# A new order of the mixing iterations, and a first stage in four groups of 256 tokens, in an eight-core hybrid block kernel

## Chip, cores and metric

One Trainium2 chip, all eight NeuronCores. Every core runs the same program on its own window of the sequence and writes 128 of the 1024 tokens; nothing is exchanged between cores. The metric is device time in microseconds (us) of the slowest core. TensorE does the matrix products (PE in the profile; its weight loads are PEld), ScalarE is ACT, VectorE is DVE, GpSimd is POOL, and SyncE (SP) issues most DMAs. Each engine works through its own list in order, and waits on semaphores.

## The reference

One residual block over x (1024 tokens, 1024 features, f32), in three sub-layers, each with an RMS norm before and after:

```
h = rms_norm(x, g_pre_mix);  proj = h @ w_in
p_rwkv, q, k, v, z_ga, z_gb = split(proj)
y_a = rwkv7_time_mix(p_rwkv, ...)         # 16 heads of 64, delta-rule state
y_b = chunk_attention(q, k, v, rel_bias)  # 16 heads of 64, own chunk of 64 and 8 before
mixed = sigmoid(z_ga) * (y_a @ w_branch_a) + sigmoid(z_gb) * (y_b @ w_branch_b)
x = x + rms_norm(mixed @ w_out, g_post_mix)
x = x + rms_norm(memory_cross_attention(rms_norm(x, ..), rms_norm(mem, ..)), ..)
x = x + rms_norm(swiglu_ffn(rms_norm(x, ..)), ..)
```

The time-mix state runs over the sequence: `S_t = S_{t-1} diag(w_t) - (S_{t-1} kk_t)(kk_t * a_t)^T + v_t k_t^T`, `y_t = S_t r_t`. Each core computes it over its whole window of 1024 tokens and keeps the output of its last 128.

## The kernel before, in words

**Precision.** Most large products are made from a high and a low part of both operands (`hi`, `lo` of the activations; `w_hi`, `w_lo` of a weight block), as three matrix products: high by high, low by high, high by low. A block of weights is 1024 by 128. ACT makes the high part by a copy, DVE or POOL the low part by a subtraction.

**The first stage, `norm_phase`.** It reads the window as eight tiles of 128 tokens (512 KB each), normalises the rows, turns them with PE transposes (which need the identity, a part of `consts`), and leaves `hi` and `lo` with features on partitions. For each tile ACT sums squares and takes a root (`root`), DVE forms the reciprocal and scales the rows (`scaled`). The tokens are worked on in groups (two groups of 512 before). For a group g and a tile kt of 128 features, `transpose_rows(g, kt)` writes one of four PSUM banks, ACT makes `hi` from it (`high`), DVE `lo` (`low`), and only then may that bank be written again. PE then has the first products in between: `first_product(b, g, kt)` for weight block 0 (`l0`, a low-rank projection) and block 1 (the key block of head pair 0), over seven of the eight feature tiles; the last is left to the mixing stage. SP issues the loads in one list: the x tiles, the identity with the parameters behind tile 3, block 0 behind tile 3, block 1 behind tile 4.

**The mixing stage, `mix_phase`.** Ten iterations of 18 slots. In iteration i the engines work on three things at once: the projections of head pair i (`k`, `v`, `ak`, `av`: split products, 24 matrix products of 512 or 320 columns for each quarter of a `k` or `v`; `r`, `aq`: 16 short ones each), the chunk matrices and the attention of pair i-1 (`A`, `B`, `TV`, `TB`, `TQ`, `TK`, `X32`, `D32`, `F`, `KE`, `QE`, `H`, `own...`; `sc` scores, `avT`, `pT0`, `pT1`, `out`), and the state of pair i-2, a chain of 14 steps `seq1` to `seq14`: each is four products of 64 by 64 on PE and then one DVE instruction (`state`, L1438) which the next step needs. The lists `PE_MIX`, `PE_NEXT`, `VEC_MIX` and `ACT_NEXT` say what stands in which slot; "fill" in `PE_MIX` stands for the projections that `PE_NEXT` gives to the slot. Iterations 0 and 1 leave out the state, iteration 8 (`PE_MIX_LAST_FULL`) has the gate products (`ga`, `gb`, L929) in place of projections and iteration 9 has the last pair's state.

PSUM is dealt out in five places: "0" (bank 6, the state steps), "1" (bank 7), X (4, 5), T (0, 1) and U (2, 3). A product on a place waits until the one before has been taken out (`emptied`). `sc` uses U, "0" and "1"; `av` writes "0" and "1" and ACT copies it out (L1285).

DVE also inverts 32 small triangular matrices per pair in 31 `levels` of two instructions (L1604, L1606); they are spread over the slots between the state steps, and `blocks` (L1635), which `X32` needs, comes after the last. POOL makes the low part of nearly every weight block (L831, 2.4 us each) and adds the attention mask. SP loads a weight block into one of two buffers when the low part (or the product) of the block two before it is done.

**The tail** (`tail_phase`, iteration 9's output on) is the same in both.

Of the kernel before, what the change touches and what calls it, by code (L numbers as in the profile page):

```python
# [30 lines left out]
P = 128  # L31
# [3 lines left out]
KT = D // P  # L35
NT = SEQ // P
HALF = 512
# [68 lines left out]
PE_MIX = {  # L106
    0: ["seq1", "A", "fill"],
    1: ["sc", "fill"],
    2: ["seq2", "B", "seq3", "fill"],
    3: ["seq4", "avT", "seq5", "fill"],  # L110
    4: ["seq6", "TV", "seq7", "fill"],
    5: ["seq8", "pT0", "up0", "fill0", "seq9", "fill1"],
    6: ["seq10", "pT1", "up1", "seq11", "fill"],
    7: ["seq12", "own", "out", "seq13", "fill"],
    8: ["seq14", "bon", "kk", "fill"],
# [8 lines left out]
    17: ["fill"],  # L124
}
PE_MIX_LAST_FULL = {**PE_MIX, 9: ["fill", "TB"], 10: ["TQ", "fill"], 11: ["TK", "fill"]}
# [290 lines left out]
def norm_phase(e):  # L417

    nc, d = e.nc, e.d
    with ExitStack() as ctx:  # L420
# [9 lines left out]
        bank = lambda g, kt: e.ps[(g * KT + kt) % len(free_banks)]  # L430
        cols = lambda g: slice(g * HALF, (g + 1) * HALF)
        block = ctx.enter_context(nc.Block())

        @block.sync
        def _(sp):
            for i in range(NT):
                sp.dma_start(xb[:, i], d["x_win"][i * P:(i + 1) * P, :]).then_inc(x_in[i], 16)
                if i == 3:
                    sp.dma_start(e.consts[:, 0:C_LOW], d["consts"][:, 0:C_LOW]).then_inc(par_in, 16)
                if i in (3, 4):  # L440
                    sp.dma_start(e.w_raw[:, i - 3], d["wblocks"][i - 3]).then_inc(e.w_in[i - 3], 16)
# [12 lines left out]

        @block.scalar
        def _(act):
# [35 lines left out]
        def _(vec):  # L492
# [17 lines left out]
            for i in range(4):  # L510
                scaled(i)
            low_of_block(0)
            low(0, range(KT))
            low_of_block(1)
            scaled(4)
            vec.wait_ge(e.const_in, 32)
            nc.vector.tensor_copy(ext[:, 0:511], ext[:, 511:512].broadcast_to([2 * PAIRS, 511])).then_inc(eps_then_ext_made, 1)
            nc.vector.memset(ext[:, 511 + REL:EXT], 0.0).then_inc(eps_then_ext_made, 1)
            for i in range(5, NT):
                scaled(i)  # L520
            low(1, range(KT))
# [8 lines left out]
        @block.tensor  # L530
        def _(pe):
            def transpose_rows(g, kt):
                n = g * KT + kt
                if n >= len(free_banks):
                    pe.wait_ge(lo_made, n - len(free_banks) + 1)
                for t in range(4):
                    if kt == 0:
                        pe.wait_ge(x_normed, 4 * g + t + 1)
                    last = nc.tensor.transpose(bank(g, kt)[:, t * P:(t + 1) * P], xb[:, 4 * g + t, kt * P:(kt + 1) * P], e.ident)
                last.then_inc(transposed, 1)  # L540

            def first_product(b, g, kt):

                if kt == 0:
                    pe.wait_ge(e.w_low, b + 1)
                pe.wait_ge(lo_made, g * KT + kt + 1)
                to = e.ps[(6, 4)[b] + g]
                nc.tensor.matmul(to, e.w_hi[:, b, kt], e.hi[:, kt, cols(g)], start=kt == 0, stop=False)
                nc.tensor.matmul(to, e.w_hi[:, b, kt], e.lo[:, kt, cols(g)], start=False, stop=False)
                nc.tensor.matmul(to, e.w_lo[:, b, kt], e.hi[:, kt, cols(g)], start=False, stop=False)  # L550

            pe.wait_ge(par_in, 16)
            for kt in range(4):
                transpose_rows(0, kt)
            for kt in range(KT - 1):
                first_product(0, 0, kt)
                if kt + 4 < KT:
                    transpose_rows(0, kt + 4)
            for kt in range(KT - 1):
                first_product(1, 0, kt)  # L560
            transpose_rows(1, 0)
            transpose_rows(1, 1)
            for kt in range(KT - 1):
                if kt + 2 < KT:
                    transpose_rows(1, kt + 2)
                for b in range(2):
                    first_product(b, 1, kt)


# [7 lines left out]
ACT_NEXT = {1: ["up high"], 3: ["k"], 4: ["bias"], 5: ["up0"], 6: ["up1", "sq"], 7: ["v"], 8: ["exps"], 9: ["root"], 11: ["ak"], 12: ["start", "r"], 13: ["am", "aq"], 15: ["split ak"], 17: ["av"]}  # L577
# [30 lines left out]
def mix_phase(e, mix):  # L608
# [271 lines left out]
    def _(pe):  # L880
        mm, tr = nc.tensor.matmul, nc.tensor.transpose

        def project(name, i, kts, spans):

            n = split_of(name, i)
            w_high, w_low = e.first_v if (name, i) == ("v", 0) else (whi[:, n % SPLITS], wlo[:, n % SPLITS])
            places, banks = PLACES[name], banks_of(name)
            if kts[0] == 0:
                pe.wait_ge(w_lo, n + 1)
            for kt in kts:  # L890
                for b, cols in spans:
                    to = banks[b][:, 0:cols.stop - cols.start]
                    mm(to, w_high[:, kt], e.hi[:, kt, cols], start=kt == 0, stop=False)  # L893
                    mm(to, w_high[:, kt], e.lo[:, kt, cols], start=False, stop=False)  # L894
                    last = mm(to, w_low[:, kt], e.hi[:, kt, cols], start=False, stop=kt == KT - 1)  # L895
                    if kt == KT - 1 and (len(places) > 1 or b == spans[-1][0]):
                        last.then_inc(filled[places[b] if len(places) > 1 else places[0]], 1)
# [1438 lines left out]
```

## Time and profile before

| | |
|---|---|
| runs shown | 840.84 and 940.15 us, median 890.5 us |
| profiled execution | 839.7 us |
| its span, slowest core (core 0) | 837.8 us; the others 833.8 to 837.8 us |
| PE busy | 797.7 us, 95% of the span, 8574 products |
| DVE, ACT, POOL busy | 596.5, 464.6, 115.0 us |
| granted clock, mean of core 0 | 0.999 |

The profiled execution took 1.9 us more than its span: that is what lies before the first and behind the last instruction. Its time is next to the lower of the two runs; the median lies between two runs that are 99 us apart. The page's first part gives busy time per engine; a wait is told as idle time before an instruction, with what released it. PE's busy share is high in nearly every part of the span, save the first 18 us.

### The profile page before, as it was taken

How to read it: one execution, taken by the hardware profiler on the slowest of the kernel's cores; microseconds unless marked ns; L12 is line 12 of the kernel's file. 1: busy time of each engine (PE TensorE's matmuls, PEld its weight loads, DVE VectorE, ACT ScalarE, POOL GpSimd, SP SyncE). 2: the span in 40 equal slices, each digit the busy share in tenths (PEclk: the TensorE clock that was granted, in tenths of full speed). 3: DMA queues.
4: the chain of work that ended last, by engine and by line, in shares of the span. 5: the costliest groups of instructions: out<-in, count | busy, mean ns of one | idle time of the engine just before them, and what ended most of it. 6: DMA issues, size and time to landing. Idle time of an engine off the chain costs nothing. (4 is left out here: it accounts for less than half of the span.)

```text
span 837.8 us, 20291 instructions; the slowest of 8 cores (833.8 to 837.8 us)
## 1 busy us (share of the span) xinstructions
PE 797.7 (95%) x8574; PEld 649.6 (78%) x8574; DVE 596.5 (71%) x1194; ACT 464.6 (55%) x709; POOL 115.0 (14%) x53
## 2 busy tenths in 40 slices
PE   3999999999999999999999999999999899999997
PEld 2778789779779878977977987894465578689975
DVE  3555797687689578668768957854665796489986
ACT  5665673556266356355526635723454366498875
POOL 0123212110311311211021131110015000000000
PEclk9999999999999999999999999999999999999999
DMA  8225222122132221212213211018993499989990
GB/s 260 92 82 167 74 79 90 29 91 89 53 87 75 71 68 51 91 29 89 90 53 87 79 68 58 26 66 273 332 283 120 126 296 324 314 258 326 324 335 34
DMA packets 37801, 116.01 MB, mean 138 GB/s; under 512 B 3888, under 2 KB 5056, under 8 KB 37712
## 3 DMA queue, kind: packets, MB, share of 16 engines
q1 hardware_dynamic: 31138, 101.22, 38.3%
q10 hardware_dynamic: 6574, 13.50, 5.2%
q8 instruction: 68, 1.11, 0.6%
q14 instruction: 21, 0.17, 0.1%
HBM read 114.13 MB, written 5.82 MB: 143 GB/s over the span
## 5 line engine op out<-in xcount | busy, mean ns | idle before, releaser
L893 PE MATMUL banks<-act_hi,w_hi 128*128 128x320 f32 (+1 forms) x484 | 179.0, 370 | 0.7 <-issue 0.4
L895 PE MATMUL banks<-act_hi,w_lo 128*128 128x320 f32 (+1 forms) x484 | 168.6, 348 | 0.0
L894 PE MATMUL banks<-act_lo,w_hi 128*128 128x320 f32 (+1 forms) x484 | 168.3, 348 | 0.0
L831 POOL TENSOR_TENSOR w_lo<-w_raw,w_hi 128x1024 fp32r<-128x1024 f32 x30 | 72.0, 2399 | 408.9 <-ACT w_hi L1164 408.9
L893 PEld LDWEIGHTS banks<-act_hi,w_hi 128*128 128x128 f32 x484 | 90.7, 187 | 17.2 <-issue 4.3
L895 PEld LDWEIGHTS banks<-act_hi,w_lo 128*128 128x128 f32 x484 | 90.9, 188 | 10.0
L894 PEld LDWEIGHTS banks<-act_lo,w_hi 128*128 128x128 f32 x484 | 91.0, 188 | 7.5
L1604 DVE TENSOR_TENSOR lane_products<-a_lanes,inverse_lanes 128x126 f32<-128x126 f32 (+22 forms) x248 | 80.1, 323 | 5.6
L1606 DVE TENSOR_TENSOR inverse_lanes<-inverse_lanes,lane_products 128x126 f32<-128x126 f32 (+22 forms) x248 | 63.8, 257 | 8.5
L1438 DVE SCALAR_TENSOR_TENSOR state<-banks,chunk_decay,chunk_add 128x64 f32<-128x64 f32 x112 | 31.6, 282 | 44.1 <-PE banks L920 43.1
L263 PE MATMUL banks<-unit_hi,y_hi 128*128 128x352 f32 (+1 forms) x150 | 51.3, 342 | 2.0 <-DVE unit_lo L251 0.8
L251 DVE TENSOR_TENSOR unit_lo<-ring,unit_hi 128x704 fp32r<-128x704 f32 (+3 forms) x54 | 47.7, 905 | 7.6 <-ACT unit_hi L242 6.6
L242 ACT ACTIVATE unit_hi<-ring 128x1024 fp32r<-128x1024 f32 (+1 forms) x44 | 40.2, 925 | 17.4 <-PE banks L281 7.5
L265 PE MATMUL banks<-unit_lo,y_hi 128*128 128x352 f32 (+1 forms) x150 | 49.8, 332 | 0.0
L264 PE MATMUL banks<-unit_hi,y_lo 128*128 128x352 f32 (+1 forms) x150 | 49.6, 331 | 0.0
L920 PEld LDWEIGHTS banks<-state,chunk_map 64*64 64x64 f32 x416 | 20.3, 131 | 34.4 <-issue 27.1
L1285 ACT ACTIVATE att_v<-banks 128x320 f32<-128x320 f32 x16 | 6.1, 435 | 63.8 <-PE banks L895 63.8
L251 DVE TENSOR_TENSOR unit_lo<-tail_more_units,unit_hi 128x704 fp32r<-128x704 f32 (+1 forms) x39 | 38.4, 1017 | 4.2 <-ACT unit_hi L242 3.6
L1647 DVE TENSOR_TENSOR row<-row,banks 128x1024 f32<-128x1024 f32 x8 | 9.8, 1222 | 40.9 <-PE banks L920 40.9
L242 ACT ACTIVATE unit_hi<-tail_more_units 128x704 fp32r<-128x704 f32 (+1 forms) x39 | 34.3, 896 | 5.5 <-PE banks L265 4.3
L970 PE MATMUL banks<-h_own,w_raw 128*128 128x129 f32 (+1 forms) x288 | 35.9, 277 | 1.3 <-DMA w_raw<-in_wblocks 1.3
L920 PE MATMUL banks<-state,chunk_map 64*64 64x64 f32 x416 | 34.1, 241 | 1.2 <-DVE state L1438 1.2
(362 smaller groups left out, 1739.7 us busy)
## 6 DMA issues: line engine op xcount, KB each, us to landing
w_raw<-in_wblocks SPq DMA_DIRECT2D x51, 512.0 KB, 3.8
ring<-in_units SPq DMA_DIRECT2D x24, 512.0 KB, 11.7
tail_more_units<-in_ffn_units SPq DMA_DIRECT2D x24, 352.0 KB, 11.2
tail_more_units<-in_units SPq DMA_DIRECT2D x16, 512.0 KB, 17.9
ring<-in_ffn_units SPq DMA_DIRECT2D x22, 352.0 KB, 9.5
ring<-in_mix_units SPq DMA_DIRECT2D x14, 512.0 KB, 13.1
bias<-bias_scratch ACTq DMA_DIRECT2D x8, 640.0 KB, 4.5
bias_scratch<-ext_scratch ACTq DMA_DIRECT2D x7, 640.0 KB
```

What stands on the lines that cost most here:

```text
L242: e.nc.scalar.activation(e.u_whi[k % SPLIT_RING][:, 0:width_of(u)], e.units[SLOT_OF[u]][:, 0:width_of(u)], ACT.Copy).then_inc(e.u_high, 1)
L251: made = e.nc.vector.tensor_tensor(e.u_wlo[k % SPLIT_RING][:, part], e.units[SLOT_OF[u]][:, part], e.u_whi[k % SPLIT_RING][:, part].bitcas ...
L263: e.nc.tensor.matmul(to, hi, w_high, start=kt == first, stop=False)
L264: e.nc.tensor.matmul(to, lo, w_high, start=False, stop=False)
L265: last = e.nc.tensor.matmul(to, hi, w_low, start=False, stop=kt == last_kt)
L831: tt(wlo[:, n % SPLITS], loaded(pool, *SPLIT_BLOCKS[n]), whi[:, n % SPLITS].bitcast(F32), ALU.subtract).then_inc(w_lo, 1)
L893: mm(to, w_high[:, kt], e.hi[:, kt, cols], start=kt == 0, stop=False)
L894: mm(to, w_high[:, kt], e.lo[:, kt, cols], start=False, stop=False)
L895: last = mm(to, w_low[:, kt], e.hi[:, kt, cols], start=False, stop=kt == KT - 1)
L920: one = lambda n: mm(*n, start=True, stop=True, skip_group_check=True)
L1604: tt(W, each(A_lane[:, s, s + 1:], pairs), row, ALU.mult).then_inc(inv, 1)
L1606: tt(T_lane[:, s + 1:, 0:pairs], T_lane[:, s + 1:, 0:pairs], W, ALU.subtract).then_inc(inv, 1)
```

## The change

In the first stage the groups have two tiles (256 tokens) instead of four, so that there are four. ACT's and DVE's lists put `root` and `scaled` of the next tiles between the halves of a group's `high` and `low`; PE's list has the transposes four feature tiles ahead of the products of block 0, across the border of a group, and block 1's products at a group's end. The identity and block 0 are loaded behind tile 1, block 1 behind tile 3. In the mixing stage the steps stand in other slots: `sc` behind `A`, the state from slot 2 on, the projections in fewer and longer runs. `skip_group_check` is a flag for the program's builder and issues nothing.

```diff
 PE_MIX = {
-    0: ["seq1", "A", "fill"],
-    1: ["sc", "fill"],
-    2: ["seq2", "B", "seq3", "fill"],
-    3: ["seq4", "avT", "seq5", "fill"],
-    4: ["seq6", "TV", "seq7", "fill"],
-    5: ["seq8", "pT0", "up0", "fill0", "seq9", "fill1"],
-    6: ["seq10", "pT1", "up1", "seq11", "fill"],
-    7: ["seq12", "own", "out", "seq13", "fill"],
-    8: ["seq14", "bon", "kk", "fill"],
+    0: ["A", "sc", "fill"],
+    1: [],
+    2: ["seq1", "B", "seq2", "fill"],
+    3: ["seq3", "avT", "seq4", "fill"],
+    4: ["seq5", "TV", "seq6", "fill"],
+    5: ["seq7", "pT0", "up0", "seq8", "fill"],
+    6: ["seq9", "pT1", "up1", "seq10", "fill"],
+    7: ["seq11", "own", "seq12", "out", "seq13"],
+    8: ["kk", "seq14", "bon", "fill"],
...
-    17: ["fill"],
+    17: [],
 }
-PE_MIX_LAST_FULL = {**PE_MIX, 9: ["fill", "TB"], ...}
+PE_MIX_LAST_FULL = {**PE_MIX, 1: ["fill"], 7: PE_MIX[7] + ["fill"], 9: ["fill", "TB"], ..., 17: ["fill"]}
-PE_NEXT = {n: [f"k{2 * n}", f"k{2 * n + 1}"] for n in range(4)}
-PE_NEXT.update({4 + n: [f"v{2 * n}", f"v{2 * n + 1}"] for n in range(4)})
+PE_NEXT = {2 * n: [f"k{4 * n + m}" for m in range(4)] for n in range(2)}
+PE_NEXT.update({3 + n: [f"v{2 * n}", f"v{2 * n + 1}"] for n in range(4)})
-PE_NEXT.update({14 + n: [f"av{n}"] for n in range(4)})
+PE_NEXT.update({14: ["av0"], 15: ["av1"], 16: ["av2", "av3"]})
...
+        TILES = 2
+        COLS = TILES * P
...
-                if i == 3:
+                if i == 1:
                     sp.dma_start(e.consts[:, 0:C_LOW], ...)
-                if i in (3, 4):
-                    sp.dma_start(e.w_raw[:, i - 3], ...)
+                if i in (1, 3):
+                    sp.dma_start(e.w_raw[:, i // 2], ...)
...
-            for i in range(4):
-                root(i)
+            low_kts, high_kts = range(KT // 2), range(KT // 2, KT)
+            root(0)
+            root(1)
             act.wait_ge(par_in, 16)
             high_of_block(0)
-            high(0, range(KT))
+            high(0, low_kts)
+            root(2)
+            high(0, high_kts)
+            root(3)
             high_of_block(1)
-            for i in range(4, NT):
-                root(i)
+            high(1, low_kts)
+            root(4)
+            high(1, high_kts)
+            root(5)
+            high(2, low_kts)
+            root(6)
+            high(2, high_kts)
+            root(7)
             high_of_block(2)
-            high(1, range(KT))
+            high(3, range(KT))
...                                   # DVE: scaled, low_of_block and low in the same order
-            for kt in range(KT - 1):
-                first_product(0, 0, kt)
-                if kt + 4 < KT:
-                    transpose_rows(0, kt + 4)
-            for kt in range(KT - 1):
-                first_product(1, 0, kt)
-            transpose_rows(1, 0)
-            transpose_rows(1, 1)
-            for kt in range(KT - 1):
-                if kt + 2 < KT:
-                    transpose_rows(1, kt + 2)
-                for b in range(2):
-                    first_product(b, 1, kt)
+            for g in range(NT // TILES):
+                for kt in range(KT):
+                    if kt < KT - 1:
+                        first_product(0, g, kt)
+                    if kt + ahead < KT:
+                        transpose_rows(g, kt + ahead)
+                    elif g + 1 < NT // TILES:
+                        transpose_rows(g + 1, kt + ahead - KT)
+                for kt in range(KT - 1):
+                    first_product(1, g, kt)
...
-ACT_NEXT = {... 5: ["up0"], 6: ["up1", "sq"], 7: ["v"], 8: ["exps"], ...}
+ACT_NEXT = {... 5: ["up0"], 6: ["sq", "up1", "v"], 8: ["exps"], ...}
 VEC_MIX = {
-    0: ["seq1", "rk"],
-    1: ["A", "sc"],
-    2: ["seq2", "B", "levels 1", "seq3", "levels 3"],
-    3: ["seq4", "sums", "up low", "levels 1", "seq5", "levels 4"],
-    4: ["seq6", "shift k", "seq7", "levels 4"],
-    5: ["seq8", "levels 1", "seq9", "levels 3"],
-    6: ["seq10", "scan0", "levels 1", "seq11", "levels 3"],
-    7: ["seq12", "own", "scan1", "seq13", "squares low", "levels 3"],
-    8: ["seq14", "shift v", "kk", "levels 1"],
+    0: ["rk", "A", "sc"],
+    2: ["seq1", "B", "levels 1", "seq2", "levels 3", "sums", "up low", "levels 2"],
+    3: ["seq3", "levels 1", "seq4", "levels 3"],
+    4: ["seq5", "shift k", "seq6", "levels 4"],
+    5: ["seq7", "levels 1", "seq8", "levels 3"],
+    6: ["seq9", "scan0", "levels 1", "seq10", "levels 2", "squares low"],
+    7: ["seq11", "own", "seq12", "scan1", "seq13"],
+    8: ["kk", "seq14", "shift v", "levels 3"],
     9: ["levels 4"],
-    10: ["levels 2"],
+    10: ["levels 3"],
```

## Rows read from the trace of the kernel before

**Rows 1.** Busy time by stretch, core 0: length, PE, PEld, DVE, ACT, POOL, clock, DMA share, GB/s

```profile
0.00:45.90 45.90, 29.88 (x148) 24.27 (x149) 21.73 (x37) 26.08 (x45) 2.56 (x5) 1.00 0.54 165
356.40:426.20 69.80, 69.24 (x925) 57.80 (x925) 52.43 (x115) 36.19 (x56) 12.48 (x5) 1.00 0.23 70
```

**Rows 2.** Instructions in order of time, first stage: start, duration, engine, line, idle before

```profile
7.47 1.06 ACT L463 ACTIVATE squares<-x_tok 128x1024 f32<-128x1024 f32 x1 [0.83 <-DMA x_tok<-in_x_win]
12.88 0.90 PE L539 MATMUL banks<-consts,x_tok 128*128 128x128 f32 x3 [12.88 <-DMA consts<-in_consts]
14.51 1.06 ACT L478 ACTIVATE w_hi<-w_raw 128x1024 fp32r<-128x1024 f32 x1 [0.60 <-DMA w_raw<-in_wblocks]
17.64 0.77 PE L548 MATMUL banks<-act_hi,w_hi 128*128 128x512 f32 x1
...
19.68 0.47 PE L548 MATMUL banks<-act_hi,w_hi 128*128 128x512 f32 x1
```

**Rows 3.** The same view: a tile's norm on ACT and DVE, and a high

```profile
29.01 1.04 ACT L463 ACTIVATE squares<-x_tok 128x1024 f32<-128x1024 f32 x1
30.70 0.75 DVE L497 TENSOR_SCALAR x_tok<-x_tok,stats 128x1024 f32<-128x1024 f32 x1
...
39.24 0.69 ACT L473 ACTIVATE act_hi<-banks,consts 128x512 fp32r<-128x512 f32 x1 [1.14 <-PE banks L539]
```

**Rows 4.** The same view, tail: neighbouring split products of 256 columns

```profile
702.16 0.28 PE L1854 MATMUL banks<-memory_hi,unit_hi 128*128 128x256 f32 x1
702.28 0.28 PE L1854 MATMUL banks<-memory_lo,unit_hi 128*128 128x256 f32 x1
```

**Rows 5.** Who PE waited for, whole span: us in total, times, longest

```profile
PE banks L920 <- ACT att_v L1285: 4.1, 7, 0.6
...
PE banks L929 <- DMA ring<-in_mix_units: 1.5, 1, 1.5
PE banks L970 <- DMA w_raw<-in_wblocks: 1.3, 1, 1.3
...
PE banks L548 <- DVE w_lo L507: 0.9, 1, 0.9
PE banks L548 <- DVE act_lo L502: 0.8, 1, 0.8
```

**Rows 6.** Instructions in order of time, PE around a state step, and `QE` with `H`

```profile
368.50 0.39 PE L894 MATMUL banks<-act_lo,w_hi 128*128 128x512 f32 x1
368.73 0.39 PE L895 MATMUL banks<-act_hi,w_lo 128*128 128x512 f32 x1
369.05 0.33 PE L920 MATMUL banks<-state,chunk_map 64*64 64x64 f32 x4
...
370.27 0.50 PE L893 MATMUL banks<-act_hi,w_hi 128*128 128x512 f32 x1
370.60 0.39 PE L894 MATMUL banks<-act_lo,w_hi 128*128 128x512 f32 x1
...
421.59 2.09 PE L920 MATMUL banks<-row 64*64 64x64 f32 x120
```

**Rows 7.** The same view, DVE in the same iteration

```profile
369.43 0.28 DVE L1438 SCALAR_TENSOR_TENSOR state<-banks,chunk_decay,chunk_add 128x64 f32<-128x64 f32 x1 [0.19 <-PE banks L920]
...
376.15 2.02 DVE L1604 TENSOR_TENSOR lane_products<-a_lanes,inverse_lanes 128x110 f32<-128x110 f32 x1
378.20 0.28 DVE L1606 TENSOR_TENSOR inverse_lanes<-inverse_lanes,lane_products 128x110 f32<-128x110 f32 x1
...
408.11 0.68 DVE L1643 TENSOR_SCALAR a_blocks<-banks 128x512 f32<-128x512 f32 x1
```

**Rows 8.** The same view, PE: `D32`, which needs the instruction at 408.11

```profile
409.69 1.38 PE L920 MATMUL banks<-a_blocks,inverse_blocks_T 32*32 32x32 f32 x64
```

**Rows 9.** The same view, iteration 0: the low squares on DVE, and the product on them

```profile
59.71 1.19 DVE L1479 TENSOR_TENSOR squares_low<-gates,squares_high 128x1024 fp32r<-128x1024 f32 x1
...
61.87 0.39 PE L993 MATMUL banks<-squares_high,head_ones 128*128 128x512 f32 x1
```

More of the change, by code:

```diff
@@ L123 @@
     16: ["fill", "QE", "H"],
-    17: ["fill"],
+    17: [],
 }
-PE_MIX_LAST_FULL = {**PE_MIX, 9: ["fill", "TB"], 10: ["TQ", "fill"], 11: ["TK", "fill"]}
+PE_MIX_LAST_FULL = {**PE_MIX, 1: ["fill"], 7: PE_MIX[7] + ["fill"], 9: ["fill", "TB"], 10: ["TQ", "fill"], 11: ["TK", "fill"], 17: ["fill"]}
 OF_STATE = [f"seq{n}" for n in range(1, STATE_STEPS + 1)] + ["yv", "Y"]
@@ L509, in _ @@
             nc.vector.memset(eps[:], EPS).then_inc(eps_then_ext_made, 1)
-            for i in range(4):
-                scaled(i)
+            low_kts, high_kts = range(KT // 2), range(KT // 2, KT)
+            scaled(0)
+            scaled(1)
             low_of_block(0)
-            low(0, range(KT))
+            low(0, low_kts)
+            scaled(2)
+            low(0, high_kts)
+            scaled(3)
             low_of_block(1)
+            low(1, low_kts)
             scaled(4)
+            low(1, high_kts)
+            scaled(5)
             vec.wait_ge(e.const_in, 32)
@@ L518, in _ @@
             nc.vector.memset(ext[:, 511 + REL:EXT], 0.0).then_inc(eps_then_ext_made, 1)
-            for i in range(5, NT):
-                scaled(i)
-            low(1, range(KT))
+            low(2, low_kts)
+            scaled(6)
+            low(2, high_kts)
+            scaled(7)
+            low(3, range(KT))
         @block.gpsimd
@@ L535, in transpose_rows @@
                     pe.wait_ge(lo_made, n - len(free_banks) + 1)
-                for t in range(4):
+                for t in range(TILES):
                     if kt == 0:
-                        pe.wait_ge(x_normed, 4 * g + t + 1)
-                    last = nc.tensor.transpose(bank(g, kt)[:, t * P:(t + 1) * P], xb[:, 4 * g + t, kt * P:(kt + 1) * P], e.ident)
+                        pe.wait_ge(x_normed, TILES * g + t + 1)
+                    last = nc.tensor.transpose(bank(g, kt)[:, t * P:(t + 1) * P], xb[:, TILES * g + t, kt * P:(kt + 1) * P], e.ident)
                 last.then_inc(transposed, 1)
@@ L546, in first_product @@
                 pe.wait_ge(lo_made, g * KT + kt + 1)
[L547 to L550, printed above, removed]
+                to = e.ps[(6, 4)[b] + g // 2][:, g % 2 * COLS:(g % 2 + 1) * COLS]
+                nc.tensor.matmul(to, e.w_hi[:, b, kt], e.hi[:, kt, cols(g)], start=kt == 0 and g % 2 == 0, stop=False, skip_group_check=True)
+                nc.tensor.matmul(to, e.w_hi[:, b, kt], e.lo[:, kt, cols(g)], start=False, stop=False, skip_group_check=True)
+                nc.tensor.matmul(to, e.w_lo[:, b, kt], e.hi[:, kt, cols(g)], start=False, stop=False, skip_group_check=True)
             pe.wait_ge(par_in, 16)
-            for kt in range(4):
+            ahead = len(free_banks)
+            for kt in range(ahead):
                 transpose_rows(0, kt)
-            for kt in range(KT - 1):
-                first_product(0, 0, kt)
-                if kt + 4 < KT:
-                    transpose_rows(0, kt + 4)
-            for kt in range(KT - 1):
-                first_product(1, 0, kt)
-            transpose_rows(1, 0)
-            transpose_rows(1, 1)
-            for kt in range(KT - 1):
-                if kt + 2 < KT:
-                    transpose_rows(1, kt + 2)
-                for b in range(2):
-                    first_product(b, 1, kt)
+            for g in range(NT // TILES):
[8 more added lines that the diff above has]
+                    first_product(1, g, kt)
 PRODUCTS = ["kk", "b", "bt", "kq", "kp", "kt", "rt", "rk"]
@@ L576 @@
 ACT_ATT = {1: ["exp0", "exp1"], 2: ["scale0", "scale1"], 3: ["avT"], 5: ["pT0"], 6: ["pT1"], 7: ["out"], 8: ["bon"]}
-ACT_NEXT = {1: ["up high"], 3: ["k"], 4: ["bias"], 5: ["up0"], 6: ["up1", "sq"], 7: ["v"], 8: ["exps"], 9: ["root"], 11: ["ak"], 12: ["start", "r"], 13: ["am", "aq"], 15: ["split ak"], 17: ["av"]}
+ACT_NEXT = {1: ["up high"], 3: ["k"], 4: ["bias"], 5: ["up0"], 6: ["sq", "up1", "v"], 8: ["exps"], 9: ["root"], 11: ["ak"], 12: ["start", "r"], 13: ["am", "aq"], 15: ["split ak"], 17: ["av"]}
 ACT_FIRST = {**ACT_NEXT, 0: ["l0"], 1: [], 4: ["tanh"], 5: [], 6: ["up0", "sq"], 7: ["up1", "v"], 8: ["bias"], 9: ["exps", "root"]}
@@ L892, in project @@
                     to = banks[b][:, 0:cols.stop - cols.start]
-                    mm(to, w_high[:, kt], e.hi[:, kt, cols], start=kt == 0, stop=False)
-                    mm(to, w_high[:, kt], e.lo[:, kt, cols], start=False, stop=False)
-                    last = mm(to, w_low[:, kt], e.hi[:, kt, cols], start=False, stop=kt == KT - 1)
+                    mm(to, w_high[:, kt], e.hi[:, kt, cols], start=kt == 0, stop=False, skip_group_check=True)
+                    mm(to, w_high[:, kt], e.lo[:, kt, cols], start=False, stop=False, skip_group_check=True)
+                    last = mm(to, w_low[:, kt], e.hi[:, kt, cols], start=False, stop=kt == KT - 1, skip_group_check=True)
                     if kt == KT - 1 and (len(places) > 1 or b == spans[-1][0]):
```

6 lines of the change are left out of this document (3 added, 3 removed).

## The prediction

> **What bounds the kernel.** I read busy time by stretch first. In a steady iteration of the mixing stage PE is busy 69.24 of 69.80 us while DVE has 52 and ACT 36 [rows 1]: order and length of PE's own list set the time. In the first stage PE is busy 29.88 of 45.90 us: there loads and the round through ACT and DVE count. Then the list of PE's waits [rows 5] and the order of time around single steps [rows 2, 6] say what PE's list loses. The profiled execution took 839.7 us (span 837.8); the sum is made against it. It stands with the lower of the runs shown, 51 us under their median, and no part of that distance is explained by the rows or used here.
>
> **First stage, loads.** Block 0 is used at 14.51 as it lands, behind four tiles and the identity; from the use of tile 1 at 7.47 to there two tiles, the identity and the block came, 1.6 MB in 7.0 us, 2.2 us for 512 KB [rows 2]. With two tiles fewer ahead it lands at about 14.5 - 4.4 = 10.1, the identity, which PE waited for until 12.88, at about 8. Tiles 2 and 3 move 2.2 us back, hidden by ACT's work on block 0 and the first four highs. The first product stood 3.1 us behind the block (17.64 - 14.51); with highs and lows of half the size it now starts at about 12.9, 4.7 us earlier.
>
> **First stage, PE's work.** 84 products of 512 columns become 168 of 256. Neighbours of 256 start 0.12 apart [rows 4], of 512 0.23 [rows 6]: 84 x 0.01 = 0.8 us more. The Trainium skill (TensorE: Matmul & The Clock Gate, "Back-to-back issue gap") has N/2.4 ns plus 2.5 for neighbours, by which halving costs 84 x 2.5 ns = 0.2 us; the sum goes by the rows. Products now alternate with two transposes instead of four, 14 changes more at some 0.1 each (the entry cost below): 1.2 us. Eight transposes fewer stand ahead of the first product: 0.7.
>
> **First stage, the new wait.** PE's list has `transpose_rows(g+1, 0)` right behind product 4 of block 0; it needs both new tiles normalised. The second one's `root` stands on ACT behind all eight highs of group g, of which the last needs `transpose_rows(g, 7)`. So from that transpose: 0.3 until it is done, 0.3 for the high (half of 0.69, [rows 3]), then from the squares to the scaled rows 29.01 to 31.45, 2.44 [rows 3]: 3.05 us. PE has one product step of 3 x 0.12 plus an entry, 0.45, to cover it. It waits 2.6 us, with products 5 and 6 and all seven of block 1 queued behind it, though their data is there. Three borders: 7.8 us. The waits of 0.9 and 0.8 [rows 5] go, and 0.6 of smaller gaps, which I take from 28.3 us against the work in them: 2.3. Bounds for a border: nothing, if the norms were ahead, to the whole 3.05; I take 2.6, since each link has a row.
> Sum: end at 12.9 + (45.9 - 17.6) + 0.8 + 1.2 + 0.7 - 2.3 + 7.8 = 49.4, against 45.9: **+3.5 us**.
>
> **Mixing, price of a run.** The last product before a state step takes 0.32 to the next start instead of 0.23, the first one after it 0.33 [rows 6]. A stretch of 128 by 128 products between others thus costs 0.2 beside its work. Counting the list there are 19 such stretches in an iteration, after the change 16 (k in two, v in four, av in three, `kk` one more): -0.6. `H` and `A` now follow each other without a change of shape: -0.1.
>
> **Mixing, the wait for av.** Seven times 0.6 [rows 5]: `seq1` stands behind `av3` and needs place "0", which ACT still copies out. Now `QE` and `H` (2.0 us from 421.59 to the next run, 120 products, [rows 6]) and `A` (64 such, 1.1) stand between, 3.1 us: -0.6 an iteration.
>
> **Mixing, new waits.** `seq12` comes behind `own` only. A step's DVE instruction starts 0.38 behind the step and takes 0.28 [rows 6, 7], so steps are 0.7 apart at least; `seq11` and `own` fill 0.45 (16 products of 17 ns as in the 120 of [rows 6], and the step): +0.25, and 0.05 for losing a shared slot with `A`. Bounds 0 and 0.4. On DVE ten levels are left behind slot 7, seven before: 3 x 0.6 = 1.8 us (two instructions of some 0.3, as the one at 378.20, [rows 7]); `kk` and `shift v` come earlier and the one level that POOL blocks there (as the 2.02 at 376.15, [rows 7]) is free, together 0.8. `blocks` and behind it the X32 instruction (end 408.79) come 1.0 later against PE; `D32` at 409.69 had 0.9 to spare [rows 7, 8]: +0.2. Bounds 0 and 1.1. The levels before slot 7, `scan0`, `sq` ahead of `up1` and the low squares fit by the same durations into the run ahead of their state steps (twelve products, 12 x 0.23 + 0.2 = 3.0 us), and POOL's splits and mask, which DVE needs for `sc`, keep the 5.7 us of k0 to k3. They cost nothing while those runs cover them; without cover the squares would cost the 1.2 of [rows 9].
> A full iteration: -0.6 - 0.1 - 0.6 + 0.3 + 0.2 = -0.8, six times: **-4.9**. Iteration 1 has two stretches fewer: **-0.4**.
>
> **Iteration 8.** av -0.6, two stretches and the join -0.5, `seq12` +0.3. PE waited 1.5 us for a gate unit [rows 5]; its load starts with the end of av, and the 3.1 us of `QE`, `H` and `A` and more have moved between: -1.5 (bounds 0 and -1.5). **-2.3**.
>
> **Iteration 0.** `kk` needs the low squares, which ended at 60.90, 1.0 ahead of it [rows 9]. Now `v6`, `v7` (12 x 0.23 and an entry, 2.9 us) stand ahead of `up1` and not between; DVE can be 1.1 earlier. `kk` waits 2.9 - 1.0 - 1.1 = 0.8. ACT copies v only behind `up1`, so the split and the load of `aq`, for which PE waited 1.3 [rows 5], come later by 1.4 in all: **+1.4**, bounds 0 and 2.5.
>
> **Sum.** 3.5 - 4.9 - 0.4 - 2.3 + 1.4 = -2.7, so 837 us, no change that a measurement can tell: runs of this kernel and the change can be told apart by about 2%, 17 us.
>
> **Rivals.**
> 1. *The border waits halve PE's speed.* The first product took 0.77, at 19.68 one took 0.47 [rows 2] and later ones 0.39 [rows 6], though the column shows a granted clock of 1.00 (2.4 GHz) for all of it [rows 1]. PE's slow time lasted from 12.88 at the earliest, with a pause in it, in products alone 2.0 us; half of it is lost, 1.0 to 3.4 a wait. At 1.9, thrice, it is 5.6: 842.6, slower than before. It decides from 2.7 us in all. For it: the longest wait of the list once the first stage has begun is 1.5 [rows 5], so nothing shows what one of 2.6 does. Against: the column stays at 1.00. The Trainium skill (same page, "Part 1: The HAM clock gate") holds the throttled state for the default and lets activity release it, by which these waits would bring slow products; no row here has such a wait. 0.2.
> 2. *No border waits.* If ACT's squares ran ahead, the stage ends at 41.6 and the total is 829.2. Against it is ACT's order. 0.12.
> 3. *DVE becomes the bound of the iteration.* With 52 of 69 us busy and ten late levels, `X32` or `D32` waits 1.1 instead of 0.2 in seven iterations: +6.3, 843. For it: 0.9 to spare is little [rows 7, 8]. 0.15.
> 4. *The av wait stays*, at `sc`, which needs the same places, only 3.1 us behind: +4.1, 841. 0.06.
> The forecast has 0.47. The range takes in all but the sum of two bad cases: 829 to 847. No case reaches 17 us alone: faster by over 2% 0.04, within 2% 0.92, slower 0.04.
>
> **What would show it.** First product at 12 to 13.5; three idle times of 2 to 3 us before L539's first transposes of a group, released by DVE's x_tok; mixing begins at 48.5 to 50.5. No wait for att_v; steady iterations of 69.0 us; a wait of 0.25 for DVE state in each. `kk` late in iteration 0. Products at 0.6 after the borders would prove rival 1, a start before 46 rival 2, an iteration over 69.8 rival 3. I am wrong altogether if the norms run ahead of the highs or PE's clock falls.

## The result, and the profile after

The changed kernel takes 1.0025 of the time of before, 95% interval 1.0016 to 1.0033: some 2.1 us more. That is no change by the 2% of the forecast, but the sign is the other one: 2.7 us less were forecast. The medians are 851.43 and 844.15 us with the disturbed runs in them; the ratio is free of these. The profiled execution took 841.42 us, its slowest core (core 7) 839.3; the cores of before span 833.8 to 837.8.

I cut the traces of all eight cores at the first product, at the first product of mixing, at each start of `A`, at `yT` and at the last product, and took the median core of each stretch (us):

| stretch | before | after | difference | forecast |
|---|---|---|---|---|
| mixing begins at | 44.7 (43.6 to 45.9) | 52.0 (49.4 to 53.8) | +7.3 | +3.5 |
| iteration 0 | 36.84 | 37.79 | +0.95 | +1.4 |
| 1 | 64.80 | 63.97 | -0.83 | -0.4 |
| 2 | 69.72 | 69.66 | -0.06 | -0.8 |
| 3 to 6, each | 69.64 | 68.57 | -1.07 | -0.8 |
| 7 | 69.64 | 69.89 | +0.25 | -0.8 |
| 8 | 80.95 | 79.74 | -1.2 | -2.3 |
| tail | 184.19 | 184.37 | +0.2 | 0 |

The rows, with 3 to 6 taken four times, add to +2.3. (The forecast counted six full iterations, these are 2 to 7.) Two things stand out: the first stage lost twice what was forecast, and iterations 2 and 7 lack the gain of their neighbours. The list of PE's waits, core 7 after, answers [rows 5] (us in total, times, longest):

```profile
PE banks L560 <- DVE x_tok L509: 8.6, 4, 2.5
...
PE banks L936 <- issue: 3.1, 3, 1.2
...
PE banks L986 <- DMA w_raw<-in_wblocks: 1.5, 2, 1.1
...
PE banks L1009 <- DVE squares_low L1495: 1.0, 1, 1.0
```

The waits for `att_v` and for the gate unit are gone. The three border waits, in front of the first transposes of a new group, are in the first row: 2.45, 2.45 and 2.48, with one of 1.3 for tile 1. (On four other cores the first of the three is 2.06.) "Issue" is time for which the profile knows no releaser. Now the first border in order of time, same core: start, duration, idle before.

```profile
20.71 0.47 PE L560 MATMUL banks<-consts,x_tok 128*128 128x128 f32 x1 [2.45 <-DVE x_tok L509]
20.84 0.56 PE L569 MATMUL banks<-act_hi,w_hi 128*128 128x256 f32 x1
21.20 0.41 PE L570 MATMUL banks<-act_lo,w_hi 128*128 128x256 f32 x1
21.41 0.41 PE L571 MATMUL banks<-act_hi,w_lo 128*128 128x256 f32 x1
...
24.05 0.28 PE L569 MATMUL banks<-act_hi,w_hi 128*128 128x256 f32 x1
24.17 0.28 PE L570 MATMUL banks<-act_lo,w_hi 128*128 128x256 f32 x1
```

Behind the wait a product takes 0.36 and 0.21 us to the next start, at 24.05 it takes 0.12. The columns of busy time by stretch (length, PE, PEld, DVE, ACT, POOL, clock, DMA share, GB/s) say why, in two of the five stretches of the stage:

```profile
20.00:25.00 5.00, 4.29 (x25) 4.29 (x25) 3.67 (x6) 3.21 (x6) 0.00 (x0) 0.66 0.96 296
25.00:40.00 15.00, 11.13 (x94) 10.66 (x92) 8.86 (x20) 10.19 (x25) 0.00 (x0) 1.00 0.08 25
40.00:45.00 5.00, 3.95 (x21) 3.95 (x22) 2.67 (x6) 2.81 (x6) 2.37 (x1) 0.66 0.13 50
```

The granted clock was at its lower level, 1.2 GHz, for part of both. Cores 4, 6 and 7 had slow products behind two of the borders, the others behind one. The Trainium skill (TensorE: Matmul & The Clock Gate, "Part 1: The HAM clock gate") holds the throttled state for the default, released by activity; the trace agrees at these borders, and at the others it shows full speed behind the same wait.

In before the same column shows 1.00 for the whole first stage [rows 1], but its start says nothing. The column counts what lies ahead of a core's first clock record as full speed, even where PE has not run at all (core 0 of before):

```profile
0.00:12.80 12.80, 0.00 (x0) 0.00 (x0) 2.81 (x7) 5.99 (x11) 0.20 (x4) 1.00 0.79 211
```

The first record, at 2.4 GHz, comes at 16.4 to 19.6 us in before and at 14.0 to 19.8 in the changed kernel, and at it the products change from 0.21 to 0.12 a start (512 columns: from 0.43 to 0.23). So PE starts at the lower level. In before the clock rose about as the first product began (0.4 us ahead of it to 2.0 behind); in the changed kernel the first product came 3.8 us earlier on the median core, and the clock rose 1.5 to 6.2 us behind it.

Then iterations 2 and 7. `QE`, `H` and `A` now make one run of 184 small products (64 by 64; 120 and 64 of them). Five of the seven runs take 2.95 us, on two cores up to 0.4 more in one of them. The other two, between iterations 1 and 2 and between 6 and 7, take 4.0 to 4.4 us on every core, since PE stops inside `A`, where no instruction waits for a semaphore. The stop of the second, core 7:

```profile
498.60 0.86 PE L936 MATMUL banks<-kq,bt 64*64 64x64 f32 x43
...
500.56 0.56 PE L936 MATMUL banks<-kq,bt 64*64 64x64 f32 x19 [1.10 <-issue]
```

Counted from 0 at the start of the run, it stands in front of product 176 between 1 and 2 and of product 165 between 6 and 7, the same on all eight cores. The part of the page on the DMA queues has a queue for instructions (packets, MB, share of time), and in the window of the first stop, 154.0 to 156.5, nothing but one of its packets moved:

```profile
q8 instruction: 69, 1.13, 0.6%
```

```profile
q8 instruction: 1, 0.02, 2.3%
```

This gave the **code-supply theory**. I counted PE's instructions in the built program: a product of two `float32r` operands and a transposition are two (load and product), a plain `float32` product four (the trace shows two pairs), an instruction that only waits one. The trace has 17,825 such records; by 69 packets of 16 KB it is 258 a packet, which I take as pages of 256. An iteration has 1,899 instructions, so page borders stand 107 instructions, 53.5 products, earlier in each next run, and after five iterations 11 earlier: 176 and 165. In these two runs the packet for a page starts 0.4 to 1.1 us after PE has entered the page ahead of it, and PE went on 2.2 to 2.7 us after the start of the packet, some 3.0 us in all. A page of small products lasts 128 x 16 ns = 2.05 us, less than that. So PE stops about a microsecond at the second of two borders that fall into one run. One more condition shows: the fourth of the seven runs has borders at products 17 and 144 and lost at most 0.4, its packet having started at or before the first border. My reading, which no run isolates, is that PE's sequencer is ahead of the products when a run begins and had entered that page earlier. The place is the same everywhere: in the order of PE's records, each stop in or right behind a run for which the profile knows no releaser, on every core of every kernel here, is in front of record 187 or 188 of a page of 256. The Trainium skill (Runtime: NRT & Kernel Launch, "Instruction fetch mechanics") has blocks of 16 KiB, 256 instructions, fetched by the engine's own DMA queue while it works, "mostly hidden"; the trace agrees with the size, and hidden it was not in these two runs.

### The profile page after: what moved, and what is told of

Its sections match the earlier page's. It is cut to its first block and busy times, and to the rows that moved or that the text cites. A ratio compares the mean times of both kernels' runs of the same rounds, so it can differ in the third digit from the quotient of the medians.

```text
span 839.3 us, 20497 instructions; the slowest of 8 cores (835.3 to 839.3 us)
## 1 busy us (share of the span) xinstructions
PE 797.5 (95%) x8658; PEld 659.5 (79%) x8658; DVE 588.4 (70%) x1210; ACT 467.7 (56%) x725; POOL 114.4 (14%) x53
## 5 line engine op out<-in xcount | busy, mean ns | idle before, releaser
L909 PE MATMUL banks<-act_hi,w_hi 128*128 128x320 f32 (+1 forms) x484 | 176.3, 364 | 0.7 <-issue 0.4
L1454 DVE SCALAR_TENSOR_TENSOR state<-banks,chunk_decay,chunk_add 128x64 f32<-128x64 f32 x112 | 31.6, 282 | 53.8 <-PE banks L936 52.9
L1620 DVE TENSOR_TENSOR lane_products<-a_lanes,inverse_lanes 128x126 f32<-128x126 f32 (+22 forms) x248 | 64.1, 259 | 5.7
L986 PEld LDWEIGHTS banks<-h_own,w_raw 128*128 128x128 f32 x288 | 33.6, 191 | 3.9 <-DVE sig_gate L1449 3.3
```

Of the source, the lines that this page charges most:

```text
L986: last = mm(banks[0][:, tokens], w[:, kt], e.h_own[:, kt, tokens], start=kt == 0, stop=kt == KT - 1)
L1620: tt(W, each(A_lane[:, s, s + 1:], pairs), row, ALU.mult).then_inc(inv, 1)
```

## The experiments

Each is told with the ratio to before of its own call, and with the median core of the stretches above.

**Either half alone.** *mix_only* has `norm_phase` of before and everything else of the change.

> The first stage of the kernel before, with the new order of the mixing iterations. Theory: the new order is worth what the two traces show between the starts of A, and nothing of it depends on the first stage: i=0 +1, i=1 -0.8, four or five full iterations -1.1 each, i=8 -0.8 to -2.5, together -6 to -8 us, ratio 0.991 to 0.993. Code-supply theory: PE's code comes in pages of 256 instructions, and a run of small products that crosses two page borders 128 products apart stops for about 1.1 us at the second. Counted through the program, this kernel has its borders 24 instructions elsewhere than the changed one: the run QE, H, A stops at about product 177 between iterations 5 and 6, perhaps at about 156 between 3 and 4, and no longer between 1 and 2 or 6 and 7 (176 and 165 in the changed kernel). Rival: the 1.1 us belongs to those two iterations, for a reason in the data flow; then it stays between 1 and 2 and 6 and 7. Second rival: the gain is a shift of the time into the following iterations; then the ratio is 0.997 or more.

Ratio 0.9969 (0.9954 to 0.9984). Iterations 2, 3, 5 and 7 took 68.6, 4 took 69.76 and 6 took 70.04, iteration 8 took 79.8 to 84.3, by core. The stops stood where they were counted, on all eight cores: in front of product 156 between 3 and 4, and of 177 between 5 and 6; none between 6 and 7, and between 1 and 2 only one of 0.5 on core 7, in front of product 135, where a border is too. Here is the second, core 0:

```profile
421.23 1.04 PE L919 MATMUL banks<-kq,bt 64*64 64x64 f32 x55
423.82 0.34 PE L919 MATMUL banks<-kq,bt 64*64 64x64 f32 x7 [1.54 <-issue]
```

So the stop goes with the place of the code, not with the iteration. The ratio is less than half of the gain I expected, and iteration 8 has most of the rest: behind run 7 a border comes at product 196, and PE stopped there for 0.7 to 2.7 us on six cores.

*stage_only* has `norm_phase` of the change and everything else of before.

> The new first stage in four groups, with the old order of the mixing iterations. Theory: all of the loss is here, mixing starts at 49.4 to 54 us instead of 43.6 to 45.9, three waits of 2.5 us before a group's first transposes, one or two stretches of about 3.3 us at 1.2 GHz behind them on each core: +5 to +8 us, ratio 1.006 to 1.010. Iterations as before, 69.64 us, wait for av 0.59; run of 120 small products without a stop, at 2.02 us. Rival: part of the late start is made good later, since the DMAs and DVE get ahead in the longer stage; then the ratio is below 1.004.

Ratio 1.0086 (1.0063 to 1.0109). Mixing began at 51.4 to 53.7 and took what it takes in before, stretch by stretch; nothing of the late start is made good. One or two slow stretches lay behind the borders of each core.

**The first stage's two losses.** In *roots_ahead* both norms of the next group come ahead of the second four highs:

```diff
             high(1, low_kts)
             root(4)
-            high(1, high_kts)
             root(5)
+            high(1, high_kts)
```

and so in groups 0 and 2, and with `scaled` and `low` on DVE.

> The changed kernel, but ACT makes both norms of the next group (and DVE both scalings) ahead of the second four highs of a group, not one ahead and one behind. Theory: the border waits are the order of ACT's list; with both norms ahead PE's first transposes of a group find their rows. The three waits of 2.45 go, replaced by waits of at most 1.3 before the fifth transposes or products of a group, since ACT has 3.0 us of norms and 4.4 of highs in a group against 7.0 of PE; the stage ends 4 to 7 us earlier than in the changed kernel, at 45 to 49, and the clock stays at 2.4 GHz behind the first products or falls once at most. Ratio 0.994 to 0.998. Stops for code at products 176 and 165 of the same two runs, between 1 and 2 and between 6 and 7, as PE's list is unchanged. Rival: the wait only moves to where the highs are now late, by the same 2.5; then mixing starts above 50 and the ratio stays at 1.002.

Ratio 0.990 (0.9884 to 0.9915), the lowest, from which *warm* and *warm14* below can't be told. Mixing began at 42.4 to 44.0, where 45 to 49 was expected, and nine us earlier than in the changed kernel: the three waits are 7.4, and the slow products behind them are priced at 1.7 by the next run. The wait did not move to the highs, as the rival had it. The rest took its times, stops in front of 176 and 165 included. PE's waits (core 7) keep one short entry for the norms, and from 20.00 us to the end of the stage PE idles 0.3 us:

```profile
PE banks L560 <- DVE x_tok L509: 0.9, 1, 0.9
```

```profile
20.00:42.40 22.40, 22.09 (x187) 21.68 (x185) 13.81 (x34) 14.95 (x34) 2.40 (x1) 1.00 0.27 95
```

*filled* keeps the waits and puts 18 products into each, thrown away:

```diff
+                        if kt + ahead == KT:
+                            pe.wait_ge(lo_made, g * KT + KT // 2 + 1)
+                            for _ in range(3):
+                                for w in range(KT - 2):
+                                    nc.tensor.matmul(bank(g + 1, 0), e.w_hi[:, 0, w], e.hi[:, w % 4, cols(g)], start=True, stop=True)
                         transpose_rows(g + 1, kt + ahead - KT)
```

> The changed kernel, with 18 products of 256 columns (2.2 us at 0.12) computed into a free transposition bank and thrown away in each of the three border waits. Theory: the slow products behind a border come from PE having been idle; with the waits filled each border costs the wait alone, the granted clock stays at 2.4 GHz from the first products' end to the end of the stage, and mixing starts 0 to 3 us earlier than in the changed kernel, by 1.5 for each slow stretch that the core had: 49 to 51 on all cores, ratio 0.999 to 1.002. Rival: the low clock belongs to the smaller products or to the alternation with transposes; then stretches at 1.2 GHz stay and the stage is as long or longer. Code-supply theory: the 54 more products move the page borders by 108 instructions; the run QE, H, A stops once, at about product 164 between iterations 5 and 6, and not between 1 and 2 or 6 and 7.

Of the stage the expectation holds: mixing began at 48.5 to 50.2 on all cores, no border has slow products behind it, and the stretch of core 7 that was at 0.66 reads

```profile
40.00:45.00 5.00, 5.00 (x45) 5.00 (x44) 1.84 (x4) 2.25 (x5) 2.09 (x1) 1.00 0.15 54
```

From the first product to mixing it took 36.75 us, the changed kernel 38.46: 1.7 is what the low clock behind the borders costs the median core. The single stop that was counted is there too, in front of product 164 between 5 and 6 (core 1 has one of 0.3 at a border at 143 as well).

But the ratio was 1.0247 (1.0225 to 1.0269), where 0.999 to 1.002 was expected. Two things are in it. The first is not shown to come from the edit: in each of its six executions at least two cores have a mean granted clock of 0.964 or less. In the profiled one these are cores 4 and 5, slow from 595 us into the tail:

```profile
595.10:754.60 159.50, 153.42 (x1067) 109.67 (x1067) 89.59 (x182) 69.60 (x123) 14.85 (x9) 0.81 0.65 213
```

They span 852.9 and 858.8 us, the other six 838.4 to 846.8. By the slowest of those six the time would be some 849 us, 1.008 of before: an estimate, from its span and the 2.2 us outside the span. The second is iteration 8, which took 84.5 to 90.5 us on these six cores instead of 79.7. Core 2, behind the seventh run:

```profile
564.11 1.11 PE L941 MATMUL banks<-kq,bt 64*64 64x64 f32 x62
567.71 1.01 PE L1029 MATMUL banks<-att_k,att_q 64*128 64x512 f32 x1 [2.49 <-issue]
```

Here a page begins at product 184. It was asked for just as SP issued eight ring units of 512 KB, and its packet started 1.5 to 4.8 us behind the border (2.4 to 5.6 after the run's start), where in the changed kernel's two stops it is 0.4 to 1.1. PE stopped for 1.7 to 5.6 us, and on five cores products at half speed follow. A second border, in products of L972 some 60 us later, stopped PE for 0.3 to 1.5 us on seven cores; on three of them the clock then fell to 0.50 for 10 us.

*shifted* is *roots_ahead* with the page borders of *filled* and without its products.

```diff
+                if name == "k2":
+                    for _ in range(PE_PADS.get(i, 0)):     # {1: 216}
+                        pe.wait_ge(own_made, 1)
```

> roots_ahead with 216 waits, long fulfilled, in PE's list inside the fifth part of iteration 1's k products (they make 108 instructions of PE's code and nothing else). The page borders then stand where they stood in filled. Code-supply theory: no stop between iterations 1 and 2 or 6 and 7; one of about 1.1 us at product 164 between 5 and 6; between 7 and 8 the page that begins right behind product 184 was asked for while eight ring units load, comes late, and PE stops there 2.5 to 6 us on every core, with slow products behind it. The time is 2 to 7 us above roots_ahead, ratio 0.992 to 0.998. Rival: the long stop in iteration 8 of filled came from its filling products or from a disturbed run; then iteration 8 takes 79.7 us as in roots_ahead and the ratio is 0.988 to 0.990. Second rival: the waits cost by themselves, 216 of 15 ns or more on the path; then iteration 1 is over 3 us longer than 64.0.

Ratio 1.0117 (1.0103 to 1.0131). Both effects came. The borders: a stop in front of 164 between 5 and 6 on all cores, none at 176 or 165, and behind run 7 one of 2.2 to 4.2 us in front of 184, with iteration 8 at 87.2. So the long stop belongs to the page, not to the filling. The second border at 0.3 to 1.5 is there too, on seven cores. Two cores also stopped at 143, for 0.3 and 0.6. The waits: iteration 1 took 74.2 instead of 64.0. Two waits share an instruction, 108 in all, so 94 ns are lost for each, 47 for a wait, three times the 15 that I had put against it. In the trace PE idles 7.7 us of the 10.2, with the last 74 instructions 108 ns apart; the rest is slow products behind, and the first third of the instructions is covered by queued products. The tail was 183.9, as before.

**Moving the stops.** *padded* is *roots_ahead* with such waits as put both borders outside the runs.

> roots_ahead with 140, 84, 84 and 164 such waits (70, 42, 42 and 82 instructions) in iterations 1, 3, 5 and 7, chosen so that no run QE, H, A begins 18 to 58 products ahead of a page border and that none of the borders of iteration 7 needs a page that is asked for while the ring loads. Code-supply theory: no stop in any of the seven runs, each 2.95 us, iterations 2 to 7 all 68.57, iteration 8 79.7; 2.2 to 2.6 us less than roots_ahead, ratio 0.986 to 0.988. Rival: the stops move to where the next pages begin and cost the same; then the ratio stays at 0.990.

Ratio 1.0069 (1.0053 to 1.0085). As counted, the stops of 1.1 are gone: all runs take 2.95 to 3.37 us, and iteration 8 takes 79.76. But the padding cost more than the stops: iteration 1 +5.4 for 70 instructions, iterations 3 and 5 +1.4 for 42, 7 +7.4 for 82. In time, core 0, iteration 1:

```profile
90.50 0.64 PE L910 MATMUL banks<-act_hi,w_hi 128*128 128x512 f32 x1 [3.58 <-issue]
```

The queued products cover a part of the waits, and the rest is idle, with slow products behind where it is long.

*warm* has six idle products between the first group's transposes and the first product.

```diff
+            idle_products(e, 7, 6)
```

> roots_ahead with six products of the identity, thrown away, between the first group's transposes and the first product, where PE waits 1.3 to 1.7 us for the low half of block 0. Theory: three to six steps of the first group run at half speed because PE was idle ahead of them (0.21 and 0.36 us a product instead of 0.12 and 0.20, 0.42 us a step); with work in the gap fewer of them do, and the stage ends 0.5 to 2 us earlier. Rival: the half speed lasts until PE has run for some time after its first start, whatever stands in the gap, and this adds nothing or delays; then mixing starts at 42.4 to 44 as in roots_ahead. Code-supply theory: 24 instructions more; stops at product 164 between 1 and 2, perhaps 153 between 6 and 7, none elsewhere.

Ratio 0.9904 (0.9892 to 0.9917). The clock's first record came at 12.2 to 16.0 us instead of 16.7 to 19.6. The products at half speed at the stage's start went from three to six steps (of three products each) to none to two, and the stretch from the first product to mixing became 1.4 shorter; mixing began at 42.3 instead of 43.0 on the median core, with a first product 0.7 later. The stops were in front of 164, 184 and 153 behind iterations 1, 3 and 6, of 0.7 to 1.5 each; the one at 184, the run's end, I had missed. That is one more than in *roots_ahead*, and it took back what the start had gained.

*split_run* is *warm* with

```diff
-    16: ["fill", "QE", "H"],
+    16: ["fill0", "QE", "fill1", "H"],
```

> warm, with av3 between QE and H in the steady iterations: the run of 184 small products becomes 60, twelve of 320 columns, and 124. Code-supply theory: no two page borders fall into 124 products, so no run stops for code anywhere and all full iterations are equal; one more change of shape costs 0.2 an iteration, so 68.75 to 68.8 each against 68.57 and the three stops of warm (1.0, 1.0 and 1.1): 1.5 to 2 us less than warm in all, ratio 0.988 to 0.989. The wait for av does not come back, since H and A, 2.0 us, stand behind av3 and it was 0.59. Rival: sc waits for av's places or H for KE's copy; then iterations are over 69.1 and the ratio is 0.991 or more.

Ratio 0.9916 (0.9894 to 0.9939). No run stopped on any core, and iterations 2 to 7 are equal:

```profile
281.20:350.20 69.00, 68.82 (x930) 57.99 (x929) 51.95 (x115) 36.15 (x55) 12.37 (x5) 1.00 0.22 71
```

But an iteration takes 68.92, 0.35 above 68.57 where I had 0.2, and four cores wait 1.3 us for a gate unit again in iteration 8. It is no gain over *warm*.

*warm14* has fourteen idle products.

> warm with fourteen idle products instead of six: 32 more instructions of PE's code ahead of everything, 1.0 us more of work in a gap of 1.3 to 1.7 us. Code-supply theory: page borders 16 products earlier in every run: first borders at 21, 95, 41, -12, 62, 9 and 83 of runs 1 to 7; one stop of 1.1 us at product 169 between 3 and 4, at most 0.3 at 149 between 1 and 2, up to 1 behind the run between 5 and 6 (product 190), none between 6 and 7. Against warm, which stopped three times for 3.1 together: 1 to 1.7 us less if the first product does not start later, 0 to 1 if it starts 0.7 later. Ratio 0.988 to 0.990. Rival: the stops belong to the iterations 1, 3 and 6 of this list; then they stay there and nothing is gained.

Ratio 0.9905 (0.9888 to 0.9922). The stops moved again to counted borders: 148 (six cores, up to 0.6, for at most 0.3 expected), 169 (all, 0.9 to 1.2), 189 (two cores, 0.25), and one of up to 0.5 at 137 on two cores. But the eight more products took 2.2 us, not 1.0, and mixing began at 44.1: nothing gained.

**One part of the mixing order.** *av_ahead* is before with `av3` ahead of `QE` and `H`, and `A` ahead of `seq1`.

> The kernel before with one part of the new order: av3 stands ahead of QE and H, and A ahead of seq1. Theory: this part takes the wait for av (0.59) and the changes between H and A, 0.7 in all; full iterations without a stop take 68.95 us instead of 69.64, and the remaining 0.4 of the changed kernel's 68.57 comes from the fewer runs. Code-supply theory: the run QE, H, A, seq1 has 188 products and stops at about 177 between 5 and 6 and at about 156 between 3 and 4; behind 7 a page is late as in mix_only. Together -4.8, +2.3 and +1 to +4: ratio 0.996 to 1.003. Rival: the fewer runs cost nothing and av_ahead alone has the 68.57.

Ratio 1.0008 (0.9995 to 1.002). A full iteration took 69.53, not 68.95. The wait for `att_v` is gone and a new one stands in front of `seq1`, which needs the chunk matrices that DVE copies from `H`, with only `A` between. PE's waits, core 0:

```profile
PE banks L920 <- DVE chunk_add L1675: 3.4, 5, 0.7
```

69.64 - 0.59 + 0.68 = 69.73; the remaining -0.2 is the stretch that went. In the changed kernel `sc` and `k0` to `k3` stand there, and the new wait doesn't exist. So this part by itself trades one wait for another, and the forecast's 0.6 for the av wait needs the state in slot 2 as well. It is also the one run that says something of the fewer runs: without them an iteration stays at 69.5, with them it is 68.57. But the state's place differs too, so their price alone is not shown. The stops were in front of 156 and 177, and at 196, as in *mix_only*.

## Why the prediction was wrong

- **First product at 12.9**: 12.5 to 13.9. Right.
- **Three border waits of 2.6 through ACT's order**: 2.45 to 2.48 (2.06 for the first on four cores), released by DVE's x_tok, and gone with ACT's order turned. The mechanism and its size were right. In *filled*, with the clock up behind the borders, mixing began at 48.5 to 50.2 against 49.4. That this fits so well is in part luck: *filled* still has the slow products at the stage's start, by an estimate 1.4 to 2.0 us (from the first product to mixing *roots_ahead* took 30.2, *warm* 28.8 and *warm14* 28.2), of which the sum had nothing, so its other terms for the stage were too high by about as much.
- **The clock behind the borders.** This is the first step that failed: the forecast had PE at full speed behind them and put the slow products aside as rival 1, with 0.2 and 1.9 for each wait. They came behind one or two of the three, for 1.7 on the median core; a falling clock was also what the forecast itself had named as the sign of being wrong altogether. Its argument against rival 1, that the column stays at 1.00, was a misreading: the slow products that it set against the column, at 17.64 to 19.6, lie ahead of the first clock record, where the column has nothing to say.
- **The profiled core.** I compared 49.4 with core 0's 45.9. Core 0 was the latest of eight before (median 44.7) and the earliest after: 1.2 more. With the 3.5 and the 1.7 this leaves 0.9 of the +7.3. A later first product (13.2 on the median core for 12.9) has 0.3 of it; the rest was not taken apart. In the sum itself 14 changes at 0.1 are 1.4, not 1.2.
- **A full iteration, -0.8**: -1.07 where PE doesn't stop. The av wait was 0.59 for 0.6. The new waits were over-sized: 0.16 in all for 0.5, with 0.09 in front of the state step behind `own` and none at `D32`. That leaves 0.64 for the fewer runs and the join, for 0.7; it is a remainder, and no run has them alone. One iteration of core 7 (columns as above) shows PE with next to no idle time:

```profile
291.00:359.60 68.60, 68.44 (x933) 57.90 (x937) 50.71 (x115) 36.13 (x55) 12.38 (x5) 1.00 0.23 72
```

- **The code.** The forecast joined `H` and `A` for a gain of 0.1 and knew no cost of it. In two of seven runs this join costs 1.1 to 1.3, and nothing in before could show it: its runs have 120 products, fewer than a page. This is the second step that failed, and the larger of the two: 2.4 in all.
- **Iteration 1** gained 0.83 for 0.4. **Iteration 0** lost 0.95 for 1.4: `kk` waited 0.96 (forecast 0.8) for the low squares, which had been 1.0 early [rows 9], but `aq`'s load was no later than before (1.55 with its second part against 1.67 on core 7).
- **Iteration 8**: -2.5 on core 0, for which -2.3 was worked out. Only four cores had waited for the gate unit, so the median core gained 1.2.
- Rival 2 was wrong as a forecast, but *roots_ahead* is that case: mixing at 43.0 instead of the 41.6 it had. Rivals 3 and 4 did not happen.

On the median core the first stage was 3.8 too low, the stops cost 2.4, and the other rows were 1.2 too high together: -2.7 became +2.3. Neither failed step turns the sign alone; the 1.7 and the 2.4 together do.

## What to carry to other kernels

Where a norm stands behind work that itself waits for PE, put the norm first: *roots_ahead* turned a loss of 0.25% into a gain of 1.0% with a handful of lines. A wait of 2.5 us costs more than itself when products follow, so count it with its slow products. And before joining runs of very small products, count PE's instructions: a join that crosses two page borders gives back more than a change of shape costs, and every edit ahead of it moves the stops to other places.

## What the runs showed of the hardware

- A run of 64 by 64 products uses up 256 instructions in 2.05 us, and the next page was usable 2.2 to 3.1 us after its packet started (all stops of all kernels). In six kernels with other counts of instructions ahead, the places of the stops (135 to 196) were at counted borders to within two products. Which border would stop PE was foretold less well: the ones at 184 in *warm*, 137 in *warm14*, 143 in *filled* and *shifted* and 135 in *mix_only* (one or two cores each, save the first) I had not expected or had ruled out.
- A page asked for as eight 512 KB loads begin came late in *filled*, *shifted*, *mix_only* and *av_ahead*: its packet started 1.5 to 6.0 us behind the border, and PE stopped for up to 5.6 us. That the loads are the cause rests on the trace; no run moved them.
- Fulfilled waits that are instructions of their own stood 108 to 112 ns apart in the long blocks on PE. What they cost the iteration, with the queued products that cover some and the slow products behind, was 77 to 94 ns each for 70 to 108 in a row and 32 ns each for 42. They are no free filler.
- Products behind a wait of 2.45 us ran at 1.2 GHz behind one or two of three borders, by core, and never where the wait was filled. It is not bound to that length: in *roots_ahead* core 6 waited 2.1 us for `aq`'s load in iteration 0, and the clock was at 0.50 from 72.9 to 76.3.
- The first products of the stage ran at half speed until the first clock record (three to six steps in *roots_ahead*); six idle products ahead of them removed most of it, and with fourteen none was left.
